# The fourth channel tile of a 31-tap depthwise convolution, computed by POOL and not by DVE

## The chip, the cores and the metric

The kernel runs on one core of a Trainium2 chip. Its time is the device time of one launch in microseconds (us). Before the change it is 1547.18 us, the median of three runs (1546.59 to 1549.49). Engines are named as the profile names them: PE (TensorE), DVE (VectorE), ACT (ScalarE), POOL (GpSimd), SP (SyncE). SBUF is the on-chip memory that all engines reach, PSUM the eight banks that PE writes.

## The reference

One decoder layer on 512 tokens of width 1024, in float32. The part around the change, with the rest in words:

```python
h = _rmsnorm(x, attn_norm_w[l])
proj = h @ w_in[l]
# group A: four DeltaNet heads; q, k, v through a 4-tap causal conv and SiLU, L2 norm of q and k,
# chunked delta rule (a 64x64 unit triangular solve per chunk and head), gated by z
# group B: the Conformer convolution
cf = proj[..., OFF_CF:]
u = cf[..., :CF_CH] * jax.nn.sigmoid(cf[..., CF_CH:])
u = _causal_dwconv(u, cf_dw_w[l]) + cf_dw_b[l]     # width 31, 512 channels, each by itself
u = jax.nn.silu(_layernorm(u, cf_ln_w[l], cf_ln_b[l]))
mix = jnp.concatenate([out_a, u], axis=-1)
x = x + mix @ w_out[l]
x = x + _moe(...)                                  # top 4 of 32 experts, every expert's weights are read
```

## The kernel before, in words

The order of every engine's work is written out by hand; engines meet only at semaphores, and each engine does its own list in that order. The kernel has three stages.

**Projection and DeltaNet preparation (to about 300 us).** The loop `for s in range(NT + 1)` goes over 24 projection tiles of 128 rows by 512 tokens: eight of the Conformer group (two per channel tile: value and gate), twelve of q, k, v (three per head), four of z. PE computes tile `s`; DVE and ACT work on tile `s - 1` and earlier. From `s = 12` on, the triangular solve of one head is woven into every three tiles: 16 steps per head, in which PE and DVE alternate. A level of it is: PE's product into `bank5` (L1583), DVE's masking out of PSUM (L1030, `level`), PE's second product into `bank7` (L1589), DVE's subtraction (L1035) and block transpose (L1039, `level_x`). Four heads follow one another, one each 44.38 us.

**The 31-tap convolution.** Each channel tile `j` (0 to 3) has 128 channels on the partitions and 512 tokens along them. Its gated input `ubuf[:, j]` is written by DVE's `cf_value(j)` (L956), which raises `proj_dve`. Its taps are 31 DVE instructions on the accumulator `cacc[:, j]`: the first is a TENSOR_SCALAR (L970), the 30 others one SCALAR_TENSOR_TENSOR each (L974: `ubuf` shifted by `k`, times the tap's weight, plus `cacc`). Every tap waits for the one before (`own.settle()`). The taps are a counter, `tap_at`: where DVE's list says `tap(n)`, the next `n` taps of the 124 stand, as long as their tile is ready. So they lie between all other steps of DVE, tile 0 first, and the last tile's 31 taps are those from 213.89 to 293.89 us. After a tile's last tap `cacc_ready` is raised; PE's `conf_mean` (L1622), after the first step of the recurrence, waits for four of them.

**POOL in this stage** squares q and k of each head (`square`, L491, 128x512, after `silu_ready`), and masks the two decay matrices of a head at its start (`mask_decays`, L496 and L498, after ACT's exponentials). PE's sum over a square is L1540. Between these POOL waits.

**The rest.** From 300 us: the recurrence over chunks, LayerNorm of the convolution's result, output projection (L1690), router; then 32 visits to experts, with the weights (12 MB each) streamed by SP's queue. SP's first weight loads wait for `proj_done` of all tiles (L379), for `op_done` (L384) and for `xn_ready` (L386), the later ones for the buffers that PE gives back.

## Time and profile before

| what | value |
|---|---|
| median of three runs | 1547.18 us |
| the profiled execution | 1547.54 us |
| its span in the trace | 1545.4 us |
| PE busy over the span | 1383.5 us (90%) |
| DVE busy over the span | 585.8 us (38%) |
| POOL busy over the span | 364.7 us (24%) |
| DVE L974, the convolution's taps | 120 instructions, 91.9 us |
| POOL L491, squares | 8 instructions, mean 1307 ns |
| POOL L496 and L498, masks | 8 instructions, mean 1321 and 1386 ns |

The shares are means over stages that have different limits, so the profile is read by stretches. A row of a timeline gives the start and the length of an instruction (or of several of the same line in one row, with "x" and their number), and in brackets how long its engine had been idle before it and what ended that idle time. A row of the chain of waits gives a start, the part of the path that this piece takes, and its engine and line; where pieces overlap, only the part that the end depends on is counted.

### The profile page before, as it was taken

What the parts mean: (1) busy time and instruction counts of PE and PEld (TensorE: products, weight loads), DVE (VectorE), ACT (ScalarE), POOL (GpSimd) and SP (SyncE); (2) the same over time, 40 slices, a digit from 0 to 9 for tenths busy, and PEclk for the clock granted to TensorE, in tenths of its full rate; (3) what the DMA queues carried; (4) which work ended last, traced back from release to release, by engine and by line L of the source; (5) the groups of instructions that cost most, each with busy time, mean ns of one, the idle gap of its engine ahead of it and who ended that gap; (6) DMA issues with size and microseconds to landing.
All of it is one profiled execution on the core that took longest, in us unless ns stands there. A gap on an engine that the chain in (4) does not pass through costs nothing.

```text
span 1545.4 us, 33728 instructions
## 1 busy us (share of the span) xinstructions
PE 1383.5 (90%) x13158; PEld 643.1 (42%) x13159; DVE 585.8 (38%) x1327; ACT 301.4 (20%) x563; POOL 364.7 (24%) x421
## 2 busy tenths in 40 slices
PE   6998889879758999999999999989999988889982
PEld 2444555555323444434444443533334433334441
DVE  2688888653443222322223222223222223222231
ACT  3113233131201112211212111221112121112122
POOL 5001111010021222332232232323223223222232
PEclk9999999979868999999999999999999999999995
DMA  9212000310267999999999999999999999999994
GB/s 306 75 55 68 15 28 1 113 52 18 105 247 265 349 369 385 404 407 396 410 400 408 408 392 407 401 408 409 406 398 404 409 408 397 408 408 405 408 353 144
DMA packets 110260, 457.74 MB, mean 296 GB/s; under 512 B 15140, under 2 KB 36132, under 8 KB 77430
## 3 DMA queue, kind: packets, MB, share of 16 engines
q1 hardware_dynamic: 86566, 427.88, 69.4%
q0 software_dynamic: 20592, 27.68, 7.6%
q10 hardware_dynamic: 3072, 1.76, 0.4%
q8 instruction: 21, 0.34, 0.1%
q14 instruction: 9, 0.07, 0.0%
HBM read 439.05 MB, written 18.22 MB: 296 GB/s over the span
## 4 chain that ended last, share of the span: by engine, by line
PE 64%; DMA 17%; DVE 11%; SPq 3%; ACT 2%; issue 2%; POOL 0%; DVEq 0%; ACTq 0%; POOLq 0%
PE bank L1828 29%; DMA ring<-in_w_gate_up_dram 16%; PE bank L1870 15%; PE bank L1523 5%; PE bank L1690 4%; PE bank L1896 3%; DVE dslots L974 2%; PE bank L1800 2%; SPq L370 2%; DVE qkbuf L998 1%; SPq L375 1%; PE bank L1589 1%; PE bank L1789 1%; PE bank L1518 1%; DMA rows<-in_x_dram 1%
## 5 line engine op out<-in xcount | busy, mean ns | idle before, releaser
L1828 PE MATMUL bank<-ring,wq 128*32 128x512 f32 x5184 | 587.0, 606 | 40.7 <-DMA ring<-in_w_gate_up_dram 38.5
L1828 PEld LDWEIGHTS bank<-ring,wq 128*32 128x32 f32 x5184 | 163.5, 112 | 414.1 <-issue 413.5
L1870 PE MATMUL bank<-dslots,intra 128*32 128x256 f32 x5056 | 301.7, 381 | 4.3 <-issue 2.1
L1870 PEld LDWEIGHTS bank<-dslots,intra 128*32 128x32 f32 x5056 | 168.1, 110 | 118.3 <-issue 30.6
L857 ACT ACTIVATE wq<-bank 128x512 f32<-128x512 f32 x128 | 66.2, 604 | 628.0 <-PE bank L1828 628.0
L541 POOL DMA_INDIRECT acc_rows<-rows,idx_out x83 | 154.1, 1856 | 45.8 <-POOL idx_out L531 25.6
L1406 DVE TENSOR_TENSOR intra<-bank,small 128x256 f32<-128x256 f32 x128 | 45.4, 418 | 293.7 <-PE bank L1896 261.5
L1523 PE MATMUL bank<-hbuf,ring 128*128 128x512 f32 x320 | 147.2, 601 | 0.0
L1331 DVE TENSOR_TENSOR small<-consts,bank 128x4 f32<-128x4 f32 x34 | 5.4, 159 | 326.3 <-PE bank L1789 326.3
L531 POOL COPY idx_in<-idx 128x4 int32 (+1 forms) x34 | 6.3, 186 | 450.2 <-PE bank L1800 387.9
L536 POOL DMA_INDIRECT wq<-xn_rows,idx_in x88 | 88.2, 1002 | 45.5 <-POOL idx_in L531 27.5
L974 DVE SCALAR_TENSOR_TENSOR dslots<-dslots,small 128x512 f32<-128x512 f32 x120 | 91.9, 765 | 2.7
L1523 PEld LDWEIGHTS bank<-hbuf,ring 128*128 128x128 f32 x320 | 58.6, 194 | 58.5 <-issue 58.4
L1413 DVE TENSOR_TENSOR zrows<-bank,small 128x256 f32<-128x256 f32 x128 | 45.4, 418 | 98.9 <-PE bank L1896 97.6
L871 ACT ACTIVATE zrows<-intra 128x1024 f32<-128x1024 f32 x32 | 33.9, 1059 | 208.6 <-DVE intra L1410 208.6
L1896 PE MATMUL bank<-consts,wq 128*128 128x128 f32 x512 | 71.7, 284 | 2.7 <-DVEq L1409 1.6
L548 POOL DMA_DIRECT2D spare<-in_gdn_dt_bias_dram x93 | 69.9, 857 | 0.2 <-issue 0.2
L1896 PEld LDWEIGHTS bank<-consts,wq 128*128 128x128 f32 x512 | 56.4, 143 | 28.9 <-issue 25.5
L531 POOL COPY idx_out<-idx 128x4 int32 (+1 forms) x32 | 5.9, 186 | 240.7 <-ACT rows L865 240.7
L1690 PE MATMUL bank<-ring,dslots 128*128 128x512 f32 x128 | 59.3, 613 | 2.8 <-DVE dslots L1155 2.8
L865 ACT ACTIVATE rows<-bank,small 128x256 f32<-128x256 f32 x128 | 50.2, 475 | 51.7 <-PE bank L1870 51.7
L1800 PE MATMUL bank<-consts,wq 128*128 128x128 f32 x264 | 36.9, 284 | 10.7 <-DMA wq<-xn_rows,idx_in 9.4
(274 smaller groups left out, 1067.5 us busy)
## 6 DMA issues: line engine op xcount, KB each, us to landing
ring<-in_w_gate_up_dram SPq DMA_DIRECT2D x256, 1024.0 KB
dslots<-in_w_down_dram SPq DMA_DIRECT2D x124, 1024.0 KB
ring<-in_w_in_dram SPq DMA_DIRECT2D x12, 1024.0 KB
ring<-in_w_out_dram SPq DMA_DIRECT2D x4, 1024.0 KB
ring<-in_w_down_dram SPq DMA_DIRECT2D x4, 1024.0 KB
rows<-in_x_dram SPq DMA_DIRECT2D x4, 512.0 KB, 7.5
hbuf<-in_x_dram SPq DMA_DIRECT2D x4, 512.0 KB, 5.0
xn_rows<-convbuf POOLq DMA_DIRECT2D x4, 512.0 KB, 3.9
```

The costliest lines, as they stand in the source:

```text
L536: pool.indirect_dma_start(out=xg[:, g, :], out_offset=None, in_=xn_q, in_offset=bass.IndirectOffsetOnAxis(ap=idx_in[:, g:g + 1], axis=0), ...
L541: pool.indirect_dma_start(out=acc_q, out_offset=bass.IndirectOffsetOnAxis(ap=idx_out[:, g:g + 1], axis=0), in_=yb[:, g, :], in_offset=None ...
L548: pool.dma_start(spare[0:1, k * H:(k + 1) * H], gdn_dt_bias[0:1, :]).then_inc(done, 16)
L857: A(hid[:, g, :], bank[g][:, :], ACT.Copy).then_inc(hid_ready, 1)
L865: ins = A(yb[:, g, :], bank[4 + g // 2][:, (g % 2) * QD:(g % 2 + 1) * QD], ACT.Copy, scale=gates[:, bass.ds(stage * GROUPS + g, 1)])
L974: own.mark(V.scalar_tensor_tensor(out=cacc[:, j, :], in0=ubuf[:, j, k:k + SEQ], scalar=PT[:, j, k:k + 1], in1=cacc[:, j, :], op0=ALU.mult, ...
L1523: ins = M(bank_of(s)[:, :], unit_ap(u)[:, c, half * P:(half + 1) * P], hT[:, c, :], start=(c == 0), stop=(c == KC - 1))
L1690: ins = M(pair[half][:, :], lhs, w, start=(kc == 0), stop=(kc == KC - 1))
L1800: ins = TR(b[:, c:c + P], xg[:, g, hh * P:(hh + 1) * P], ident)
L1828: ins = M(bank[g][GROUP * j:GROUP * (j + 1), :], xT[:, g, c % 2, (c // 2) * GROUP:(c // 2 + 1) * GROUP], w[:, :, j * QD:(j + 1) * QD], sta ...
L1870: ins = M(b[GROUP * j:GROUP * (j + 1), col:col + QD], actT[:, g, c % 2, (c // 2) * GROUP:(c // 2 + 1) * GROUP], w[:, cc, j * QD:(j + 1) * QD],
L1896: ins = TR(bank[6 + g // 2][:, c:c + P], hid[:, g, half * QD + hh * P:half * QD + (hh + 1) * P], ident)
```

## The change

A constant `POOL_TILES = 1` is added. DVE's tap counter ends after three tiles. POOL gets a counter of its own over the 31 taps of tile 3. POOL has no instruction in this kernel that multiplies by a column and adds a tensor, so each tap but the first becomes two instructions: a TENSOR_SCALAR that writes the product to a new 128x512 buffer `tap`, and a TENSOR_TENSOR that adds it to `cacc[:, 3]`; each waits for the one before. That is 31 TENSOR_SCALAR and 30 TENSOR_TENSOR, all with SBUF operands. POOL's loop goes over the slots `s = 8` to 24: two taps behind each square, three in a slot without one.

```diff
+        tap = view(dslots, o0, SEQ)
+        o0 += SEQ
...
+        POOL_TILES = 1
...
+            tap_at = [0]
+
+            def taps(n):
+
+                for _ in range(n):
+                    j, k = divmod(tap_at[0], TAPS)
+                    j += CT - POOL_TILES
+                    if j >= CT:
+                        return
+                    if k == 0:
+                        pool.wait_ge(proj_dve, j + 1)
+                        own.mark(nc.gpsimd.tensor_scalar(cacc[:, j, :], ubuf[:, j, 0:SEQ], PT[:, j, 0:1],
+                                                         PT[:, j, TAPS:TAPS + 1], ALU.mult, ALU.add))
+                    else:
+                        own.settle()
+                        own.mark(nc.gpsimd.tensor_scalar(tap, ubuf[:, j, k:k + SEQ], PT[:, j, k:k + 1],
+                                                         None, ALU.mult))
+                        own.settle()
+                        own.mark(nc.gpsimd.tensor_tensor(cacc[:, j, :], cacc[:, j, :], tap, ALU.add))
+                    tap_at[0] += 1
+                    if k == TAPS - 1:
+                        own.settle()
+                        pool.sem_inc(cacc_ready, 1)
+
             pool.wait_ge(ga_ready, 1)
+            pool.wait_ge(params_ready, 1)
             for s in range(Q0, NT + 1):
...
                 i = s - 1 - Q0
                 if 0 <= i < 3 * H and i % 3 < 2:
                     square(*divmod(i, 3))
+                    taps(2)
+                else:
+                    taps(3)
+            taps(POOL_TILES * TAPS)
...
-                    if j > j_max or j >= CT:
+                    if j > j_max or j >= CT - POOL_TILES:
                         return
...
-            while tap_at[0] < CT * TAPS:
+            while tap_at[0] < (CT - POOL_TILES) * TAPS:
                 taps(1, CT)
```

**POOL's list.** Before, from the end of its set-up; L491 is a square, L496 and L498 mask the decays:

```order
L481 MEMSET dslots 128x4x30
L491 TENSOR_TENSOR sqbuf<-qkbuf 128x512 x2
L496 TENSOR_TENSOR dslots<-dslots,consts 128x512
L498 TENSOR_TENSOR dslots<-dslots,consts 128x512
L491 TENSOR_TENSOR sqbuf<-qkbuf 128x512 x2
```

After, from the masks of the first head on (now L499 and L501; a square is L494, a tap L518 and L521):

```order
L499 TENSOR_TENSOR dslots<-dslots,consts 128x512
L501 TENSOR_TENSOR dslots<-dslots,consts 128x512
L494 TENSOR_TENSOR sqbuf<-qkbuf 128x512
L518 TENSOR_SCALAR dslots<-dslots,small 128x512
L521 TENSOR_TENSOR dslots<-dslots 128x512
L518 TENSOR_SCALAR dslots<-dslots,small 128x512
L521 TENSOR_TENSOR dslots<-dslots 128x512
L494 TENSOR_TENSOR sqbuf<-qkbuf 128x512
L518 TENSOR_SCALAR dslots<-dslots,small 128x512
L521 TENSOR_TENSOR dslots<-dslots 128x512
```

Two taps stand behind the first square of a head; behind the second square follow five, of which the last two rows are the first, and then the next head's masks. Ten taps stand ahead of the first head's masks, seven in each of the heads 0, 1 and 2, and none in head 3.

**DVE's list in head 2**, from the third level of the solve to the fifth. Before (L974 is a tap, L1025 the scaling of k by its norm, L998 three taps of the 4-wide convolution):

```order
L1030 TENSOR_TENSOR dslots<-bank,consts 128x512
L974 SCALAR_TENSOR_TENSOR dslots<-dslots,small 128x512
L1025 SCALAR_TENSOR_TENSOR qkbuf<-qkbuf,sqbuf 128x512
L974 SCALAR_TENSOR_TENSOR dslots<-dslots,small 128x512 x3
L1035 TENSOR_TENSOR dslots<-dslots,bank 128x512
L1039 STREAM_TRANSPOSE dslots<-dslots 128x512
L995 TENSOR_SCALAR vbuf<-convbuf,small 128x512
L998 SCALAR_TENSOR_TENSOR vbuf<-convbuf,small,vbuf 128x512 x3
```

After:

```order
L1062 TENSOR_TENSOR dslots<-bank,consts 128x512
L1057 SCALAR_TENSOR_TENSOR qkbuf<-qkbuf,sqbuf 128x512
L1067 TENSOR_TENSOR dslots<-dslots,bank 128x512
L1071 STREAM_TRANSPOSE dslots<-dslots 128x512
L1027 TENSOR_SCALAR vbuf<-convbuf,small 128x512
L1030 SCALAR_TENSOR_TENSOR vbuf<-convbuf,small,vbuf 128x512 x3
```

The four taps of this place are gone (the lines have moved by 32). DVE's list up to 213.89 us of the old timeline is the same as before; behind it the 31 taps of tile 3 are left out wherever they stood: 3 at the end of head 1, 13 in head 2, 15 in head 3.

## Rows read from the trace of the kernel before

**Rows 1.** The page's slices: DVE's busy tenths in 40 slices of the span
```profile
DVE  2688888653443222322223222223222223222231
```

**Rows 2.** Busy time by stretch (start:end, us, then busy per engine, clock, DMA)
```profile
90.00:128.00 38.00, 34.10 (x90) 16.15 (x89) 33.67 (x47) 11.35 (x14) 2.89 (x2) 0.97 0.17 56
172.00:216.00 44.00, 38.29 (x179) 23.02 (x178) 37.75 (x60) 14.14 (x20) 5.03 (x4) 1.00 0.06 17
260.00:300.00 40.00, 36.39 (x180) 22.74 (x179) 31.74 (x50) 5.46 (x12) 3.11 (x2) 1.00 0.08 27
```

**Rows 3.** The chain of waits, 101 to 104 us (start, us, engine and line)
```profile
101.45 1.42 DVE dslots L974
...
102.90 0.76 DVE dslots L974
```

**Rows 4.** Timeline of POOL: a square under DVE's taps, another without
```profile
100.91 1.41 POOL L491 TENSOR_TENSOR sqbuf<-qkbuf 128x512 f32<-128x512 f32 x1 [76.71 <-DVE qkbuf L1016]
...
350.48 1.04 POOL L519 TENSOR_TENSOR dslots<-dslots 128x512 f32<-128x512 f32 x1 [17.89 <-ACT dslots L762]
```

**Rows 5.** Timeline at 310 us: DVE's L1164 beside the last of five POOL instructions
```profile
310.51 4.18 DVE L1164 SCALAR_TENSOR_TENSOR zrows<-zrows,dslots 128x512 f32<-128x512 f32 x4
...
312.06 1.48 POOL L519 TENSOR_TENSOR dslots<-dslots 128x512 f32<-128x512 f32 x1
```

**Rows 6.** Timeline at 231 us: one square, and DVE beside it
```profile
231.37 0.69 DVE L1030 TENSOR_TENSOR dslots<-bank,consts 128x512 f32<-128x512 f32 x1
231.97 0.67 DVE L995 TENSOR_SCALAR qkbuf<-convbuf,small 128x512 f32<-128x512 f32 x1
...
230.87 1.48 POOL L491 TENSOR_TENSOR sqbuf<-qkbuf 128x512 f32<-128x512 f32 x1 [10.02 <-DVE qkbuf L1016]
```

**Rows 7.** Groups of instructions on POOL, 0 to 17 us (busy us, mean ns)
```profile
L440 POOL MEMSET intra<- 128x1024 f32 x1 | 0.9, 942 | 0.0
...
L431 POOL MEMSET consts<- 128x128 f32 x1 | 0.2, 206 | 0.0
```

**Rows 8.** Timeline of DVE and PE in head 1, 197 to 208 us
```profile
197.65 0.74 DVE L974 SCALAR_TENSOR_TENSOR dslots<-dslots,small 128x512 f32<-128x512 f32 x1
198.31 0.69 DVE L1025 SCALAR_TENSOR_TENSOR qkbuf<-qkbuf,sqbuf 128x512 f32<-128x512 f32 x1
198.91 2.33 DVE L974 SCALAR_TENSOR_TENSOR dslots<-dslots,small 128x512 f32<-128x512 f32 x3
201.15 0.68 DVE L1035 TENSOR_TENSOR dslots<-dslots,bank 128x512 f32<-128x512 f32 x1
...
202.99 2.33 DVE L998 SCALAR_TENSOR_TENSOR vbuf<-convbuf,small,vbuf 128x512 f32<-128x512 f32 x3
...
207.23 0.69 DVE L1035 TENSOR_TENSOR dslots<-dslots,bank 128x512 f32<-128x512 f32 x1 [0.65 <-PE bank L1589]
...
197.88 1.13 PE L1589 MATMUL bank<-dslots 128*128 128x128 f32 x8
```

**Rows 9.** Timeline ahead of head 0: waits of DVE and of PE
```profile
96.52 0.49 DVE L995 TENSOR_SCALAR qkbuf<-convbuf,small 128x512 f32<-128x512 f32 x1 [0.79 <-ACT convbuf L676]
...
125.53 1.63 PE L1557 MATMUL bank<-qkbuf 128*128 128x128 f32 x8 [3.90 <-DVE qkbuf L1025]
```

**Rows 10.** Timeline of DVE and PE in head 3, 262 to 287 us
```profile
262.27 2.44 DVE L974 SCALAR_TENSOR_TENSOR dslots<-dslots,small 128x512 f32<-128x512 f32 x2
...
282.82 3.11 DVE L974 SCALAR_TENSOR_TENSOR dslots<-dslots,small 128x512 f32<-128x512 f32 x4
285.84 0.68 DVE L1035 TENSOR_TENSOR dslots<-dslots,bank 128x512 f32<-128x512 f32 x1
...
283.05 1.13 PE L1589 MATMUL bank<-dslots 128*128 128x128 f32 x8
...
286.58 1.16 PE L1583 MATMUL bank<-dslots 128*128 128x128 f32 x8 [1.54 <-DVE dslots L1035]
```

**Rows 11.** Waits of SP's own queue (us in total, times, longest)
```profile
SPq L370 <- PE bank L1690: 108.9, 1, 108.9
```

## The prediction

> **What bounds the kernel now.** I read the slices first. DVE is six to eight tenths busy in slices 2 to 8 and near two tenths behind them [rows 1]: the change touches 54 to 300 us, where DVE is the fullest engine beside PE. By stretch DVE is busy 33.67 of 38 us ahead of the heads, 37.75 of 44 us in head 1 and 31.74 of 40 us in head 3, and POOL 2.89, 5.03 and 3.11 us [rows 2]. POOL has the time; the question is who pays for its use. Then the waits: at 96.52 us DVE has waited 0.79 us for PE's tile, and from there to PE's wait of 3.90 us at 125.53, which DVE's norm ends, DVE's list sets the pace [rows 9]. Inside a head DVE and PE alternate: what DVE does between a PE product and its own L1035 counts only as far as it outlasts the product. Everything behind 300 us hangs on this stage through events: SP's queue sits 108.9 us ahead of one weight load until the output projection is done [rows 11]. So a shift at 300 us reaches the end one for one, and I add it whole.
>
> **What POOL and DVE do to each other.** Two taps on DVE's chain, 1.4 us apart, take 1.42 and 0.76 us [rows 3]. The long one lies under a POOL square, which itself takes 1.41 us, against 1.04 us for the same operation with DVE away [rows 4]. At 310 us four DVE instructions with two SBUF inputs take 4.18 us, where the taps take 0.76 each, and the POOL instruction among them 1.48 [rows 5]. That is turn taking: one POOL instruction, one DVE instruction, never both. A DVE instruction that reads PSUM (L1030) keeps its 0.69 us under a POOL square, while the TENSOR_SCALAR behind it is stretched from 0.49 to 0.67 [rows 6, 9]. So a POOL addition costs a DVE tap in its way 1.42 - 0.76 = 0.66 us, and nothing when DVE reads PSUM or waits.
>
> The Trainium skill ("SBUF — State Buffer", section "SBUF: two separate sides") says that DVE and GpSimd share one pair of ports under an exclusive lock, which a DVE instruction with two SBUF inputs takes against a GpSimd instruction that reads SBUF, and that the loser blocks. By that rule, the rows above agree, and it speaks against this change: the taps moved read SBUF, and so do their neighbours on DVE.
>
> POOL's product has no row. It reads one tensor. Its length is bounded below by a POOL instruction that only writes: 206 ns for 128 columns and 942 for 1024 [rows 7], so 0.82 ns a column and 0.52 us for 512; and above by the two-input 1.04 us [rows 4]. I take 0.75 us, near the middle. It holds DVE up by its own length less what the addition's 0.66 us leaves over from 1.04, so 0.75 - 0.38 = 0.37 us (bounds 0.14 and 0.66).
>
> "GPSIMD Engine Reference" of the Trainium skill (section 3.1) puts a body of one input near one cycle an element and tensor_tensor at 2.6, which by my estimate from it makes the product about 0.6 us. The sum below would then be 3.5 us smaller.
>
> **The cost, place by place** (addition 0.66, product 0.37).
> Ahead of head 0: ten taps, 9 additions and 10 products. DVE does taps, 4-wide convolutions and norms there, nearly all with two SBUF inputs or in the way as L995 is, so I let all meet: 9 x 0.66 + 10 x 0.37 = 9.6 us. DVE's wait of 0.79 us [rows 9] swallows that much, a wait for ACT another 0.5. Left: 8.3 us, all on DVE's path.
> Heads 0 and 1: seven POOL taps each. Two lie behind the first square, where DVE has three L998 (the same as those at 202.99 [rows 8]): product, addition, product, 1.4 us. The other five start behind the second square and meet the five instructions from 197.65 to 201.15 us [rows 8], about half of them additions: 2.6 us. A little (0.2) at single taps. 4.2 us a head, 8.4 for both. The DVE instructions between (L1030, L1035 from PSUM) let the rest of POOL's pass.
> Head 2: the first group costs 1.4 again. DVE's own taps are gone there, so the second group runs on under the next L995 and three L998: two additions and two products, 2.1 us. 3.5 us.
> Together 8.3 + 8.4 + 3.5 = 20.2 us.
> POOL's own duties: a tap in the crowd is 1.42 + about 1.1 us, so two are 5 us. Between a head's two squares DVE's list has L995, three L998, L1035, L1039, a tap, L1030 and L1016, some 7 us by the lengths in [rows 6, 8], so the second square is not late. The five taps behind it are 12 us, and the masks of the next head stand behind five levels of the solve. POOL is busy 5.03 of 44 us in a head [rows 2] and would be 22 to 23. The last tap is done in head 2, a whole head ahead of `conf_mean`. The added wait on `params_ready` is long met.
>
> **The gain.** The 31 taps that leave DVE are 23.6 us of its time at 0.76, but most stand in the shadow of PE. The four behind a head's last L1035: hidden, PE's next products and the broadcast of the next head come in a row. The single ones before an L1035 that waits (such as the one ahead of 207.23, wait 0.65 [rows 8]) or before an L1030: hidden. What counts in head 2: the tap behind L1016, 0.66 us by the distance from 197.65 to 198.31; and the four around L1025. L1035 begins at 201.15, PE's L1589 was over at 197.88 + 1.13 = 199.01 [rows 8]: 2.1 us. With 0.1 at the hidden ones, 2.8 us. (With POOL in the way L1025 may itself be stretched by 0.6; the slack behind it holds that.) What is late next there is PE.
> Head 3 has no POOL taps. At its start two taps take 2.44 us where 1.5 would do [rows 10]: they lie under the masks, and hold these up in turn; without them the masks and the step behind come some 1.2 us sooner (between 0.9, the stretch alone, and 1.7). The tap behind L1009: 0.66. The four at 282.82: L1035 begins at 285.84, and PE had done at 283.05 + 1.13; PE then stood idle for 1.54 us, which is what can be had [rows 10]. Two more at 287 are hidden by PE's projection matmuls. 3.4 us.
> Gain 6.2 us; its bounds are nothing and, if every tap had been on the path, 24.
>
> **The sum.** 1547.5 (profiled execution, 2.1 us of it outside the span) + 20.2 - 6.2 = 1561.5 us. The median of the runs shown is 0.4 us below that execution, so I say 1561.
>
> **The rivals.**
> A. Only the additions block; a one-input product slips by. For it: no row shows a one-input POOL instruction against DVE. Against it: the lone 1-input DVE L995 is itself held up by POOL, so one input is no pass. Ahead of head 0: 5.9 - 1.3 = 4.6; heads 0 and 1: 0.7 + 1.65 + 0.1 each, 4.9; head 2: 2.0. 11.5 - 6.2 = 5.3: 1552.5 us.
> B. The product is as long as the addition and costs 0.66 too. Then 19 x 0.66 - 1.3 = 11.2; heads 0 and 1 8 x 0.66 + 0.2 and, as POOL's five taps now last 14 us, two more meetings with the L998 of 202.99, 6.8 each; head 2 4.7. 29.5 - 6.2 = 23.3: 1570.5 us.
> C, the other side: faster. One mechanism: in heads 0 to 2 POOL's instructions fall into DVE's PSUM-reading stretches and waits, and ahead of head 0 into its waits, and the gain of 6.2 us stays. For it: L1030 at 231.37 is untouched [rows 6]. It decides once fewer than 31% of the meetings that I count take place (6.2 of 20.2). With a tenth of them: 2 - 6.2: 1543 us. Against it: ahead of the heads DVE is 89% busy with the kind that is held up, and that part alone costs 8.3.
> D. Cost and gain cancel within 0.2%: the meetings are at a third. 1547 us.
>
> **How the numbers follow.** The forecast (both block, product near 0.75) 0.52, A 0.18, B 0.16, C 0.09, D 0.05. 0.2% is 3.1 us, about what a measurement of this kernel tells from no change. C gives faster 0.09; D and a small part of A same 0.06; the rest slower 0.85. The likeliest case's own range is 1556 to 1567. For 8 in 10 I leave out C, half of D and the far ends: from 1549 to 1573. The upper end takes in B and some half-speed clock of PE, which will wait longer than now ahead of 125.53 and between the levels.
>
> **What would show each step.** Right: DVE taps (now L1006) with a mean near 1.1 us between 90 and 128 us, POOL additions (L521) at 1.4 to 1.5 us against 1.04; head 0 beginning about 8 us later; heads 0 and 1 at 48 to 49 us each in place of 44.4; head 2 within 1 us of before; head 3 3 us shorter; the recurrence beginning at about 313 us in place of 299, and the experts' stage unchanged in length. POOL products between 0.5 and 1.06 us by themselves, each row of them with DVE's two-input instructions stretched beside it. Wrong: taps of 0.75 us under POOL products (A); squares or masks late, with PE's L1540 waiting for POOL longer than before (POOL too slow, beyond B); heads of 44 us or less (C).

## The result and the profile after

The changed kernel takes 1566.62 us, the median of four runs (1566.20 to 1569.15), against 1547.42 us before (1546.59 to 1549.49, four runs). The ratio is 1.0122, with a 95% interval of 1.0108 to 1.0136: 19.2 us slower. The forecast was 1561 us, 14 us slower. The sign was as forecast and the time is inside the range, and the mechanism held in the main: DVE's instructions that read SBUF are held up by POOL's that read it. Several terms of the working were mis-sized; the largest of them, the stall at an addition, was too small, and PE's clock, which the sum left out, took 1.5 us in head 2.

The page of the changed kernel, first its line of the engines, then groups of instructions (line, engine, operation, names and shapes, count; busy us, mean ns):

```profile
PE 1386.9 (89%) x13158; PEld 647.3 (41%) x13159; DVE 593.0 (38%) x1296; ACT 301.1 (19%) x563; POOL 459.9 (29%) x482
...
L1006 DVE SCALAR_TENSOR_TENSOR dslots<-dslots,small 128x512 f32<-128x512 f32 x90 | 78.2, 869 | 2.3
...
L518 POOL TENSOR_SCALAR dslots<-dslots,small 128x512 f32<-128x512 f32 x30 | 55.4, 1848 | 2.2
```

DVE executes 31 instructions fewer, and is busy for 7 us more (593.0 against 585.8). The 90 taps left on it take 869 ns each, where the 120 of before took 765. POOL is busy for 95 us more, and 55.4 of these are the products, 1.85 us each. That is the first number which the prediction had wrong: it took 0.75.

By stretches of the heads, the same view as [rows 2] (start:end, length; busy us of PE, PEld, DVE, ACT and POOL with counts; clock, DMA share, GB/s). The bounds are the last `cf_value`, the starts of the four heads and that of the recurrence:

```profile
86.50:135.00 48.50, 36.03 (x90) 16.98 (x89) 45.19 (x47) 11.34 (x14) 33.84 (x21) 0.90 0.13 44
135.00:183.80 48.80, 38.14 (x169) 22.36 (x169) 43.86 (x61) 14.13 (x20) 28.13 (x18) 0.96 0.14 44
183.80:232.70 48.90, 40.56 (x182) 24.16 (x181) 41.81 (x57) 14.13 (x20) 28.14 (x18) 0.97 0.06 18
232.70:279.10 46.40, 40.07 (x181) 24.51 (x181) 33.22 (x47) 14.13 (x20) 25.96 (x18) 0.96 0.01 5
279.10:315.90 36.80, 35.55 (x176) 22.52 (x176) 21.18 (x35) 5.77 (x11) 2.69 (x2) 1.00 0.09 33
```

Of the kernel before, the stretch ahead of head 0 and heads 1 to 3:

```profile
89.60:127.60 38.00, 34.10 (x90) 16.15 (x89) 33.63 (x46) 11.37 (x15) 2.89 (x2) 0.98 0.17 56
...
172.00:216.40 44.40, 38.69 (x181) 23.37 (x180) 37.79 (x61) 14.14 (x20) 5.03 (x4) 1.00 0.06 20
216.40:260.70 44.30, 38.59 (x181) 23.34 (x180) 37.84 (x60) 14.15 (x20) 5.03 (x4) 1.00 0.01 5
260.70:300.40 39.70, 36.09 (x175) 22.32 (x175) 31.73 (x49) 5.72 (x11) 3.11 (x2) 1.00 0.09 29
```

Ahead of head 0, DVE does the same list in 45.19 us in place of 33.63. That is 11.6 us more; the stretch is 10.5 longer, so its waits swallowed 1.1. In head 1 DVE has 4 instructions fewer (57 for 61), and 4.0 us more of busy time. In head 2, where 13 taps are gone from its list, its busy time is only 4.6 us less, and the head is longer all the same. Only head 3, where POOL does no taps, is shorter.

How one engine holds up the other is read from the chain of waits behind POOL's first square. The changed kernel, 100 to 107 us (start, the part of the path, engine and line; L1006 is a tap):

```profile
100.29 1.42 DVE dslots L1006
...
101.74 1.07 DVE dslots L1006
...
102.83 0.76 DVE dslots L1006
...
103.62 1.65 DVE dslots L1006
...
105.29 1.07 DVE dslots L1006
...
107.14 1.42 DVE qkbuf L1027
```

and POOL's timeline over the same time:

```profile
99.67 1.48 POOL L494 TENSOR_TENSOR sqbuf<-qkbuf 128x512 f32<-128x512 f32 x1 [4.11 <-DVE qkbuf L1048]
101.14 1.99 POOL L518 TENSOR_SCALAR dslots<-dslots,small 128x512 f32<-128x512 f32 x1
103.22 1.49 POOL L521 TENSOR_TENSOR dslots<-dslots 128x512 f32<-128x512 f32 x1
104.81 1.88 POOL L518 TENSOR_SCALAR dslots<-dslots,small 128x512 f32<-128x512 f32 x1
106.77 1.49 POOL L521 TENSOR_TENSOR dslots<-dslots 128x512 f32<-128x512 f32 x1
```

A DVE tap takes 0.76 us if nothing is in its way. Under the square it is 1.42 (as in [rows 3]), at a product 1.07, and at an addition 1.65. So a product costs DVE 0.31 us, an addition 0.89. Two products start 104.81 - 101.14 = 3.67 us apart, and in that time DVE does one tap of 1.07, one of 0.76 and one of 1.65: three taps, 1.2 us held up. The product is long (1.88 to 1.99 us), yet it stops DVE only once and for a short time; a second tap runs beside it at full speed. Length and stall are two different things here. The two long taps end alike, 0.56 us behind the POOL instruction (101.71 for 101.15, 105.27 for 104.71); but the square was done 0.86 us after the tap's start and the addition 1.09, and that is the difference between 0.66 and 0.89.

### The profile page after: what moved, and what is told of

It is laid out like the page before. It is cut to its first block, busy times and chain, and to the rows that moved or that the text cites. A ratio compares the mean times of both kernels' runs of the same rounds, so it can differ in the third digit from the quotient of the medians.

```text
span 1564.8 us, 33758 instructions
## 1 busy us (share of the span) xinstructions
PE 1386.9 (89%) x13158; PEld 647.3 (41%) x13159; DVE 593.0 (38%) x1296; ACT 301.1 (19%) x563; POOL 459.9 (29%) x482
## 4 chain that ended last, share of the span: by engine, by line
PE 64%; DMA 14%; DVE 12%; SPq 6%; issue 2%; ACT 2%; POOL 0%; another core or an unknown queue 0%; DVEq 0%; ACTq 0%; POOLq 0%
PE bank L1860 28%; PE bank L1902 15%; DMA ring<-in_w_gate_up_dram 12%; PE bank L1555 4%; PE bank L1722 4%; SPq L378 3%; PE bank L1928 3%; SPq L373 3%; DVE dslots L1006 2%; PE bank L1550 2%; PE bank L1832 2%; DVE qkbuf L1030 1%; PE bank L1621 1%; PE bank L1615 1%; PE bank L1821 1%
## 5 line engine op out<-in xcount | busy, mean ns | idle before, releaser
L1555 PE MATMUL bank<-hbuf,ring 128*128 128x512 f32 x320 | 149.6, 609 | 0.0
L1555 PEld LDWEIGHTS bank<-hbuf,ring 128*128 128x128 f32 x320 | 59.2, 196 | 59.6 <-issue 59.5
L1006 DVE SCALAR_TENSOR_TENSOR dslots<-dslots,small 128x512 f32<-128x512 f32 x90 | 78.2, 869 | 2.3
L1928 PE MATMUL bank<-consts,wq 128*128 128x128 f32 x512 | 71.7, 284 | 2.7 <-DVEq L1441 1.6
L518 POOL TENSOR_SCALAR dslots<-dslots,small 128x512 f32<-128x512 f32 x30 | 55.4, 1848 | 2.2
```

Of the source, the lines that this page charges most:

```text
L518: own.mark(nc.gpsimd.tensor_scalar(tap, ubuf[:, j, k:k + SEQ], PT[:, j, k:k + 1], None, ALU.mult))
L1006: own.mark(V.scalar_tensor_tensor(out=cacc[:, j, :], in0=ubuf[:, j, k:k + SEQ], scalar=PT[:, j, k:k + 1], in1=cacc[:, j, :], op0=ALU.mult, ...
L1555: ins = M(bank_of(s)[:, :], unit_ap(u)[:, c, half * P:(half + 1) * P], hT[:, c, :], start=(c == 0), stop=(c == KC - 1))
L1928: ins = TR(bank[6 + g // 2][:, c:c + P], hid[:, g, half * QD + hh * P:half * QD + (hh + 1) * P], ident)
```

## Experiments

For the comparisons I use the distances between the starts of six instructions that each kernel executes in the same order: the last `cf_value` (L988 of the changed kernel), the first subtraction of each head (L1078, four times), and the copy of the recurrence's first state (L1206); behind them stands the first instruction that reads `conf_mean` (L1165). The table gives each distance less that of before, in us, from one profiled execution each. "Sum" adds the five stretches. Where nothing was changed, the distances agree within 0.02 us in nearly all cases. Where the same work gives different distances, PE's clock is behind most of it, as said below the table.

| kernel | ahead of head 0 | head 0 | head 1 | head 2 | head 3 | sum | `conf_mean` |
|---|---|---|---|---|---|---|---|
| before, absolute | 37.98 | 44.35 | 44.38 | 44.38 | 39.71 | 210.80 | 4.57 |
| the change | +10.54 | +4.50 | +4.50 | +2.02 | -2.94 | +18.6 | +1.65 |
| gain only | 0.00 | -0.01 | -0.02 | -2.57 | -2.94 | -5.5 | +0.01 |
| cost only | +10.53 | +5.16 | +4.49 | +4.52 | -0.02 | +24.7 | +0.01 |
| additions only | +7.63 | +6.14 | +6.49 | +0.46 | -2.94 | +17.8 | +0.01 |
| products only | +1.83 | +1.15 | +2.35 | -1.65 | -2.94 | +0.7 | +1.70 |
| two-operation product | +9.35 | +6.64 | +6.72 | +2.93 | -2.94 | +22.7 | +1.65 |
| writes only | +0.33 | +1.47 | -0.02 | -2.09 | -2.94 | -3.2 | +0.01 |
| POOL from head 0 on | -0.01 | +4.01 | +4.79 | +0.55 | -2.18 | +7.2 | +0.01 |
| DVE's taps spread | -0.02 | -2.11 | -2.12 | -2.10 | -1.62 | -8.0 | +1.65 |
| spread, ten taps on POOL | -4.99 | -2.10 | -2.11 | -2.10 | +2.24 | -9.1 | +1.65 |

Four of the kernels leave out part of tile 3's taps, so that the later stages work on other data. In all four the stretch from the router to the end, the experts' stage, is 20 to 22 us longer (20.5, 22.2, 20.6 and 20.3 us, in the order of the sections below), whatever POOL did before. For these four the whole times say nothing of the change, and only the table is compared.

**PE's clock in these distances.** In every kernel PE's granted clock stands at its lower level, 1.2 of 2.4 GHz, for some short stretches. Where DVE is late anyway this costs nothing: in head 1 of the change the clock fell behind PE's wait of 3.68 us at 216.60 us, the next four L1555 took 3.17 us for 1.88, and DVE was later still. Where DVE waits for PE, it costs. Head 2 of the change and head 2 of "POOL from head 0 on" hold the same work, with the same wait of PE for DVE in it, 2.38 us, and their instructions on DVE keep the same distances up to this wait. Behind it only the change has the lower clock (the stretch by its busy times, with the clock third from the end, and PE's next product of the solve):

```profile
268.00:272.00 4.00, 4.00 (x16) 2.83 (x15) 2.23 (x4) 3.16 (x4) 3.73 (x4) 0.57 0.00 0
...
269.97 1.91 PE L1615 MATMUL bank<-dslots 128*128 128x128 f32 x8
```

The same stretch of "POOL from head 0 on", where that product takes 1.16 us:

```profile
258.00:262.00 4.00, 3.68 (x20) 2.57 (x21) 2.65 (x5) 3.94 (x5) 3.82 (x3) 1.00 0.00 0
```

DVE then waits for PE, and head 2 ends at +2.02 in the change and at +0.55 in the other: 1.47 us of the change's head 2 are the clock. What decides whether the clock falls behind such a wait is open. Followed instruction by instruction in the same way, the lower clock makes up 1.0 us of head 0 and 2.7 us of head 1 with additions only, 1.0 us of head 1 with products only, 1.0 and 1.1 us of heads 0 and 1 with the two-operation product, and nothing of heads 0 and 1 of the change. In head 0 of the cost-only kernel it makes DVE wait 1.35 us for 0.23; DVE then misses an addition that it meets in the change (0.65 us for 1.74), its next wait is 0.6 us longer, and 0.66 us is left.

### The gain by itself

DVE does three tiles. POOL does only the first tap of tile 3; the 30 others are left out of the result.

```diff
-                    if k == TAPS - 1:
+                    if k == 0:
                         own.settle()
                         pool.sem_inc(cacc_ready, 1)
+                        tap_at[0] = TAPS
```

> DVE does three tiles as in the changed kernel, and POOL does only the first tap of tile 3; its other 30 taps are left out. This shows the gain by itself. Theory (the prediction's): most of DVE's taps stand in PE's shadow, so removing 31 of them (24 us of DVE) gives back only about 6 us: about 1541 us, head 2 at 41.6 us and head 3 at 36.5, ahead of head 0 nothing. Rival: the gain is much larger (10 to 24 us, 1523 to 1537 us) and the collisions cost that much more than 20 us. Second rival: something after 300 us takes part of it back, the shift at 305 us being larger than that of the end.

Measured: 1563.55 us (1548.80 before), with the experts' stage 20.5 us longer. Up to the recurrence it is 5.5 us shorter than before: 2.57 in head 2, 2.94 in head 3, and nothing anywhere else. Of the 23.6 us of DVE time that were taken away, 18 had been hidden. The gain of 6.2 us was judged nearly right, 0.2 too large in head 2 and 0.5 in head 3.

### The cost by itself

POOL does its 31 taps into an accumulator of its own, which nobody uses, and DVE does all 124.

```diff
-        tap = view(dslots, o0, SEQ)
+        tap, pacc = zr[:, 2, :], zr[:, 3, :]
...
-                        own.mark(nc.gpsimd.tensor_tensor(cacc[:, j, :], cacc[:, j, :], tap, ALU.add))
+                        own.mark(nc.gpsimd.tensor_tensor(pacc, pacc, tap, ALU.add))
...
-                    if j > j_max or j >= CT - POOL_TILES:
+                    if j > j_max or j >= CT:
```

> DVE does all 124 taps as before, and POOL does its 31 taps as well, into an accumulator of its own that nobody reads (its buffers lie in the later rows of z, and DVE waits for POOL's last tap before it writes them). This shows the cost by itself. Theory: the taps on POOL cost 10 us ahead of head 0, 4.5 us in heads 0 and 1 each as in the changed kernel, and in head 2 the same 4.5, since DVE's taps are back: about 24 us, 1571 us. Rival (the cost comes from POOL being late with squares and masks): the same total, but with PE's wait for the square and DVE's wait for the masks longer, and DVE's instructions at their old lengths.

Measured: 1570.43 us (1567.76 to 1572.29), ratio 1.0142 [1.0121, 1.0163]. The cost is 24.7 us up to the recurrence. Cost and gain add up: 24.7 - 5.5 = 19.2, against 18.6 of the change itself. Ahead of head 0 it is 10.53 against 10.54. Ahead of head 0 and in heads 0 and 1 there is no gain to subtract, and in head 3 no cost. In head 2 both act, and that they add up there too (4.52 - 2.57 = 1.95, against 2.02) is luck: 1.47 of the 2.02 are PE's clock. Without it POOL's taps cost 0.55 + 2.57 = 3.1 us in head 2 when DVE's own taps are gone, and 4.5 when they are there. The cost as a whole is more than four times the gain.

### Additions only

The 30 products are left out; POOL adds the cleared `tap` to `cacc[:, 3]` 30 times.

```diff
                         own.settle()
-                        own.mark(nc.gpsimd.tensor_scalar(tap, ubuf[:, j, k:k + SEQ], PT[:, j, k:k + 1],
-                                                         None, ALU.mult))
-                        own.settle()
                         own.mark(nc.gpsimd.tensor_tensor(cacc[:, j, :], cacc[:, j, :], tap, ALU.add))
```

> The changed kernel with POOL's 30 products left out (it adds a constant buffer 30 times, written once). In the changed kernel's trace a DVE tap under an addition is stretched by 0.88 us and one under a product by 0.31. Theory (each instruction holds DVE for its own share): ahead of head 0 9 x 0.66 to 0.88 = 6 to 8 us remain, heads 0 and 1 about 3 each; total 1547 + 13 - 6 = 1552 to 1556 us. Rival (the product, the longest POOL instruction at 1.88 us, makes most of the cost): 1547 us or less.

Measured: 1587.22 us, with the experts' stage 22.2 us longer. Ahead of head 0 it is +7.63 us, as expected, and in heads 0 and 1 +6.14 and +6.49, twice what was expected. The additions alone make a head longer than additions and products do together. The timeline of DVE and POOL in the kernel with additions only, head 0 (L519 an addition, L1004 a tap of DVE, L1055 its norm, L1065 the solve's subtraction):

```profile
159.56 7.63 POOL L519 TENSOR_TENSOR dslots<-dslots 128x512 f32<-128x512 f32 x5
...
163.25 1.15 DVE L1004 SCALAR_TENSOR_TENSOR dslots<-dslots,small 128x512 f32<-128x512 f32 x1
...
164.32 1.75 DVE L1055 SCALAR_TENSOR_TENSOR qkbuf<-qkbuf,sqbuf 128x512 f32<-128x512 f32 x1
...
169.24 0.68 DVE L1065 TENSOR_TENSOR dslots<-dslots,bank 128x512 f32<-128x512 f32 x1
```

The same place of the changed kernel, head 1:

```profile
210.70 1.17 DVE L1006 SCALAR_TENSOR_TENSOR dslots<-dslots,small 128x512 f32<-128x512 f32 x1
...
215.87 0.67 DVE L1067 TENSOR_TENSOR dslots<-dslots,bank 128x512 f32<-128x512 f32 x1
...
208.41 1.56 POOL L518 TENSOR_SCALAR dslots<-dslots,small 128x512 f32<-128x512 f32 x1
...
224.41 1.27 POOL L521 TENSOR_TENSOR dslots<-dslots 128x512 f32<-128x512 f32 x1
```

This is the run that PE waits for: tap, norm, three taps, subtraction. From its start to the subtraction it takes 201.15 - 197.65 = 3.50 us before [rows 8], 215.87 - 210.70 = 5.17 with the change (in head 0 as well), and 169.24 - 163.25 = 5.99 with additions only, in head 0. With additions alone, the five of them follow one another within 7.63 us, and three lie in this run. With products between them the five taps stretch over 17.3 us (208.41 to 225.68), and three of the additions come behind the subtraction. So what a POOL instruction costs depends on the place on which it falls. The heads as wholes don't show this alone: in head 1 of the additions-only kernel only two additions meet the run, which takes 4.97 us, and without the clock's 1.0 and 2.7 us its heads 0 and 1 would be 5.1 and 3.8 us longer than before, 0.6 more and 0.7 less than the change's 4.5.

### Products only

The additions are left out; POOL writes 30 products.

```diff
-                        own.settle()
-                        own.mark(nc.gpsimd.tensor_tensor(cacc[:, j, :], cacc[:, j, :], tap, ALU.add))
                     tap_at[0] += 1
```

> The changed kernel with POOL's 30 additions left out. Theory: a product holds DVE 0.31 us: 10 x 0.31 = 3 us ahead of head 0 and 1 us in each head, less the gain of 6: about 1546 us, and the product 1.88 us long in the crowd and 1.56 by itself. Rival (cost goes with POOL's busy time, of which the products are more than half): 1556 us.

Measured: 1569.25 us, with the experts' stage 20.6 us longer. Ahead of head 0 the ten products cost 1.83 us. Its chain of waits behind the first square (L1004 a tap of DVE):

```profile
101.85 1.07 DVE dslots L1004
...
102.95 0.76 DVE dslots L1004
...
103.73 1.07 DVE dslots L1004
```

1.07 and 0.76 alternate, and the next tap takes 0.76 again: a product stops every second tap for 0.31 us. Ten of them give 3.1 us, and the waits ahead of head 0 swallow 1.3 of it. That answers rival A: the product does not slip by, but it is the cheaper part by far. It also answers rival B: the product is longer than the addition, 1.9 against 1.4 us, and costs a third of it. Of head 1's +2.35 us, 1.0 is PE's clock.

### A shorter product

The product with two operations, times the weight plus 0.0, in place of one. Nothing else differs.

```diff
                         own.mark(nc.gpsimd.tensor_scalar(tap, ubuf[:, j, k:k + SEQ], PT[:, j, k:k + 1],
-                                                         None, ALU.mult))
+                                                         0.0, ALU.mult, ALU.add))
```

> The changed kernel with POOL's product written with two operations (times the weight, plus 0.0) in place of one. The only two-operation TENSOR_SCALAR of the changed kernel took 1.07 us, the 30 with one operation 1.56 to 1.99. Expected: 1.1 us here too. Theory (what counts is how many of POOL's instructions meet DVE's chain where DVE sets the pace, not how long POOL is busy): POOL's taps come closer together, so more additions fall into the one stretch of a head where DVE is late, as with additions alone (6.1 and 6.5 us a head): not faster than the change, 1566 to 1572 us. Rival (cost goes with POOL's busy time, about 20 us less): 1556 to 1560 us.

Measured: 1572.57 us (1570.24 to 1574.35), ratio 1.0142 [1.0114, 1.0171]. Groups of instructions on POOL of this kernel (busy us, mean ns):

```profile
L521 POOL TENSOR_TENSOR dslots<-dslots 128x512 f32<-128x512 f32 x30 | 46.3, 1542 | 2.5
L518 POOL TENSOR_SCALAR dslots<-dslots,small 128x512 f32<-128x512 f32 x30 | 28.4, 946 | 2.2
```

and of its timeline in head 1 the ends of the run of above and one of POOL's products:

```profile
215.00 0.74 DVE L1006 SCALAR_TENSOR_TENSOR dslots<-dslots,small 128x512 f32<-128x512 f32 x1
...
221.21 0.67 DVE L1067 TENSOR_TENSOR dslots<-dslots,bank 128x512 f32<-128x512 f32 x1
...
211.88 0.69 POOL L518 TENSOR_SCALAR dslots<-dslots,small 128x512 f32<-128x512 f32 x1
```

The product falls from 1848 to 946 ns, POOL is busy 22.5 us less (437.4 against 459.9), and the stage is 4.1 us longer than with the long product (22.7 against 18.6). The starts say the same of the product's length: by itself it is followed by its addition after 0.78 us, the long one after 1.64. The additions grow from 1405 to 1542 ns in the mean: more of them meet DVE. Ahead of head 0, where POOL's ten taps all meet DVE in either kernel, the shorter product does save 1.2 us; in heads 0 and 1 it costs 2.1 and 2.2 us, since more of the five taps behind the second square now lie in the run that PE waits for: it takes 221.21 - 215.00 = 6.21 us, against 5.17 with the long product and 3.50 without POOL. DVE's stalls make 1.2 us of each of the two; the other 1.0 comes behind the run, where PE has waited 4.72 us, its clock falls, and DVE waits for it. A faster POOL made the stage longer. The whole times don't separate the two kernels: the intervals of their ratios to the kernel before overlap.

### Writes only

Products and additions are both replaced by POOL MEMSETs of `tap`, so tile 3 keeps only its first tap.

```diff
-                        own.mark(nc.gpsimd.tensor_scalar(tap, ubuf[:, j, k:k + SEQ], PT[:, j, k:k + 1],
-                                                         None, ALU.mult))
+                        own.mark(nc.gpsimd.memset(tap, 0.0))
                         own.settle()
-                        own.mark(nc.gpsimd.tensor_tensor(cacc[:, j, :], cacc[:, j, :], tap, ALU.add))
+                        own.mark(nc.gpsimd.memset(tap, 1.0))
```

> The changed kernel with POOL's products and additions replaced by as many MEMSETs of the buffer tap, so tile 3 has one tap only: POOL writes SBUF and reads none. Theory (the two engines take turns at reading): DVE's taps keep 0.75 us, and the stage up to conf_center is as long as with no POOL taps at all, 5.5 us shorter than before. Rival (any POOL instruction on SBUF, or POOL's semaphores, holds DVE up): ahead of head 0 several us longer. Only the time up to conf_center is compared, since the layer's later data differ.

Measured: 1565.74 us, with the experts' stage 20.3 us longer. Groups of this kernel from 88 to 126 us, DVE's taps and POOL's writes:

```profile
L1005 DVE SCALAR_TENSOR_TENSOR dslots<-dslots,small 128x512 f32<-128x512 f32 x27 | 22.0, 814 | 0.7
...
L518 POOL MEMSET dslots<- 128x512 f32 x9 | 4.9, 546 | 0.4
```

The taps' mean is 814 ns beside 18 of POOL's writes, against 803 of before for the same stretch, 1037 with the change. Beside a write each tap takes 0.75 us, as before; the mean is higher by one tap that meets POOL's first instruction of tile 3, which still reads. As many POOL instructions, to the same buffer, behind the same waits, and DVE's taps are untouched: it is POOL's reading of SBUF that holds up DVE's instructions with two SBUF inputs, not its issue, its semaphores or its writing.

The Trainium skill's page "SBUF — State Buffer" (section "SBUF: two separate sides") gives the condition, for a DVE instruction with two SBUF inputs, as a GpSimd instruction that reads SBUF. By that rule the writes let the taps pass and both products and additions block them; this pair of kernels agrees, with +0.33 us against +10.5 us.

The 0.33 us ahead of head 0 are not the taps' either. They are one TENSOR_SCALAR of DVE, beside a write:

```profile
115.43 0.73 POOL L518 MEMSET dslots<- 128x512 f32 x1
...
115.62 0.82 DVE L1026 TENSOR_SCALAR vbuf<-convbuf,small 128x512 f32<-128x512 f32 x1
```

It takes 0.82 us here and 0.48 before. So DVE's TENSOR_SCALAR, which has one SBUF tensor as input, can be held up by POOL's writing alone. The same instruction behind the first square of a head takes 1.12 us for 0.67 in head 0 and 1.34 in head 2, where it is 0.88 in the gain-only kernel; in head 1 it keeps its 0.66 us, and the write beside it takes 0.80 in place of 0.52.

Head 0 is 1.47 us longer in this kernel: 0.45 of it is that TENSOR_SCALAR, and 1.01 PE's clock. PE waits 2.0 us for the subtraction in both kernels (up to 156.62 us here, 157.51 before). Behind it the granted clock of PE is 1.00 before; here PE is at half of it for some 3 us (windows of 4 us from 154 and 158: 0.89 and 0.68), and at the next subtraction DVE waits 1.66 us for PE in place of 0.65. What made the clock fall in the one and not in the other is not shown.

### No POOL taps ahead of head 0

POOL's taps begin in head 0: seven in each of the heads 0, 1 and 2, and ten in head 3.

```diff
-                    taps(2)
+                    taps(2 if s >= Q0 + 4 else 0)
                 else:
-                    taps(3)
+                    taps(3 if s >= Q0 + 4 else 0)
```

> The changed kernel with POOL's 31 taps begun in head 0 and not ahead of it: 7 in each of heads 0 to 2 and 10 in head 3, where DVE has no taps. Theory (the cost hangs on the place): the 10.5 us ahead of head 0 are gone, heads 0 to 2 stay at +4.5, +4.5 and +2, head 3 gives up 0 to 3 of its 2.9 us: 1556 to 1559 us. Rival (31 taps cost what they cost wherever they are): 1564 us or more. Second rival: the last tap is late for conf_mean and the recurrence waits for it.

Measured: 1554.30 us (1552.27 to 1556.53, ten runs), ratio 1.0032 [1.0020, 1.0045]: still slower than before by 5.4 us, and 12.3 us better than the change by the medians. The 10.54 us ahead of head 0 are gone, to 0.01 us; the ten taps cost 0.76 us in head 3 in their place (-2.18 for -2.94). Head 3's DVE list is short of 15 taps, so it has the room. Heads 0 and 1 cost nearly what they cost in the change (4.01 and 4.79 for 4.50 and 4.50). Head 2 costs 0.55 for 2.02, with the same work, since PE's clock does not fall in it; the expectation had it at +2, and the whole came out 2 us under the expected 1556 to 1559. Ten of POOL's 31 taps carried 10.5 of the 18.6 us.

### All taps on DVE, spread over PE's shadow

The kernel before, with no tap on POOL. In one slot of each head, the three taps that stood between the norm and the subtraction are taken away. One of them goes behind `silu`, into a place where DVE waited for PE, one into the head's last slot, and one is left for the end of head 3, where DVE has little else to do.

```diff
+                first, last = 5 in steps, GDN_STEPS - 1 in steps
...
-                        jobs += [tap(1), tap(1), lambda: norm(s - 2), tap(3)]
+                        jobs += [tap(2 if last else 1), tap(1), lambda: norm(s - 2), tap(3 if last else 0)]
+                        if first:
+                            jobs[2] = lambda: (silu(p), taps(1, CT - 1))
```

> The kernel before with all 124 taps on DVE, some of them moved in DVE's list: in each head the three taps behind the norm of k go, one is put behind the second SiLU and one before the last subtraction, where DVE waits 1.3 us for PE, and four come behind the last subtraction of head 3. Theory (a tap in PE's shadow is free, one elsewhere 0.66 to 0.79 us): heads 0 to 2 lose about 2 us each and head 3 about 1.5: 1541 us, more than the whole gain of taking 31 taps off DVE (5.5 us). Rival (DVE's total of work in the stage sets its length): no change, 1548 us.

Measured: 1539.42 us (1537.26 to 1542.64, five runs), ratio 0.9930 [0.9909, 0.9951]: it beats both kernels, 9.5 us under the runs of before beside it. The timeline of DVE in head 1 (L974 a tap, L1025 the norm, L1035 the solve's subtraction):

```profile
191.66 0.69 DVE L1035 TENSOR_TENSOR dslots<-dslots,bank 128x512 f32<-128x512 f32 x1 [0.62 <-PE bank L1592]
...
194.24 0.74 DVE L974 SCALAR_TENSOR_TENSOR dslots<-dslots,small 128x512 f32<-128x512 f32 x1
194.90 0.68 DVE L1025 SCALAR_TENSOR_TENSOR qkbuf<-qkbuf,sqbuf 128x512 f32<-128x512 f32 x1
195.64 0.69 DVE L1035 TENSOR_TENSOR dslots<-dslots,bank 128x512 f32<-128x512 f32 x1
```

In [rows 8] three taps of 2.33 us stand between L1025 and L1035; here none does, and the run takes 1.40 us from tap to subtraction. A tap now stands in the wait ahead of the subtraction before it, of which 0.62 us are left. Heads 0 to 2 are 2.1 us shorter each, which is what the prediction had found as the slack between DVE and PE at this place (201.15 - 199.01), and head 3 is 1.6 shorter. That is 8.0 us up to the recurrence, more than the 5.5 of giving a tile away, since it is had in four heads in place of two, and it costs POOL nothing.

### The spread kernel, with ten taps on POOL in head 3

The last ten taps of tile 3 go to POOL in head 3 alone, with the short product and an accumulator of its own, added once by DVE. DVE has ten taps fewer ahead of head 0.

```diff
+                if s == Q0 + 4 + 3 * (H - 1):
+                    pool.wait_ge(norm_ready, 2 * H)
...
+                    for k in range(TAPS - POOL_TAPS, TAPS):
+                        first = k == TAPS - POOL_TAPS
...
-                        jobs += [tap(4), lambda: norm(s - 2), tap(3)]
+                        a, b = {Q0 + 1: (2, 2), Q0 + 2: (2, 1), Q0 + 3: (2, 2)}.get(s, (4, 3))
+                        jobs += [tap(a), lambda: norm(s - 2), tap(b)]
+                if s == NT:
+                    jobs[1] = merge
```

> The spread of the run before (DVE's taps moved into PE's shadow), and POOL takes ten taps again, but only the last ten of tile 3, in head 3 alone, where nothing of DVE's is late: an accumulator of its own in the squares' buffers, products with two operations (0.69 us alone), one DVE addition in the wait ahead of the last z tile. DVE's taps are ten fewer ahead of head 0. Theory (a POOL tap costs nothing where DVE is not the engine that is waited for, and a DVE tap ahead of head 0 costs 0.79 us): ahead of head 0 up to 7.9 us less, limited by PE's pace there, head 3 0 to 2 us longer: 1531 to 1535 us, against 1539.4 without POOL. Rival (POOL's taps hold up DVE's hidden taps in head 3 so much that these come out of the shadow, or POOL's last tap is late): 1540 us or more.

Measured: 1540.17 us (1537.91 to 1542.21, six runs), ratio 0.9948 [0.9931, 0.9965]: no better than the spread kernel. Ahead of head 0 it gains 4.99 us, though the ten taps were 7.9 us (0.79 from one start to the next), and in head 3 it gives 3.86 back (+2.24 for -1.62). The timeline of DVE in this kernel, ahead of head 0 (L1042 the norm) and in head 3 (L991 a tap):

```profile
110.32 0.69 DVE L1042 SCALAR_TENSOR_TENSOR qkbuf<-qkbuf,sqbuf 128x512 f32<-128x512 f32 x1 [1.15 <-ACT sqbuf L725]
...
262.43 2.41 DVE L991 SCALAR_TENSOR_TENSOR dslots<-dslots,small 128x512 f32<-128x512 f32 x2
```

With the taps gone, the norm comes too early and waits for ACT's factor, 1.15 us here and 1.80 at the next norm, at 119.07: what is late next there is ACT, and 2.9 of the gain go to it. In head 3 two taps take 2.41 us where two alone would take 1.5: POOL's ten lie beside them. That was the rival of the expectation, not its theory.

## Why the prediction was right or wrong

**The bound, and who pays for POOL.** Right. DVE is what the stage waits for ahead of head 0, and POOL's taps are paid for by DVE's. PE's wait at the head's start, 3.90 us in [rows 9], grew with it. The changed kernel, timeline of PE (L1057 is DVE's norm, which releases it):

```profile
132.89 2.08 PE L1589 MATMUL bank<-qkbuf 128*128 128x128 f32 x8 [9.26 <-DVE qkbuf L1057]
```

The four taps ahead of that norm, from 127.82 us on, take 4.42 us, 1.1 each, and PE stands for 9.26 us.

**The addition, 0.66 us.** Mis-sized: it is 0.89 (1.65 - 0.76) for an addition that follows a product, and this is the term that carried the miss. The 0.66 was read from the square of [rows 3], the first instruction of a train on POOL, and both kernels agree on it. An addition inside the train comes 0.23 us later to its turn and holds the tap up by so much more; why it comes later is not shown. With 9 additions that is 2.1 us ahead of head 0.

**The product, 0.75 us long and 0.37 of stall.** The length failed: it takes 1.56 us by itself (the POOL row of 208.41 above, beside DVE's reads of PSUM) and 1.88 to 1.99 beside taps, outside both bounds, since the upper one was the two-input instruction's 1.04 us and one input with one operation was taken to be no slower. The stall, 0.31, came out close to the 0.37 by luck, for it is not the product's own length less what DVE has left over. With it falls "one POOL instruction, one DVE instruction, never both": it holds for additions, but beside a product of 1.9 us the second tap runs at its full speed. The two-operation product is near the length that I had assumed, 0.69 us by itself and 0.95 in the mean, and near the 0.6 us of the estimate that stands beside the sum, but the change does not use it. "A lone product of 0.5 to 1.06 us" was the test for this step, and it missed.

**Ahead of head 0, 8.3 us.** Measured 10.54. DVE's busy time grew by 11.6, for 9.6 assumed: 9 x 0.89 + 10 x 0.31 = 11.1. The waits swallowed 1.1, for 1.3.

**Heads 0 and 1, 4.2 us each.** Measured 4.50 and 4.50. Errors offset, so that the nearness is luck. The group behind the first square costs 1.18 (three L1030 at 200.14 us take 3.51, for 2.33), for 1.4. The run ahead of the subtraction grew by 1.67 (5.17 - 3.50), for 2.6 assumed, since the long product spreads the five taps over 17 us in place of 12. What the 4.2 left out came behind the subtraction, where the prediction let the rest of POOL's instructions pass. Timeline of DVE in the changed kernel, head 1:

```profile
217.69 3.52 DVE L1030 SCALAR_TENSOR_TENSOR vbuf<-convbuf,small,vbuf 128x512 f32<-128x512 f32 x3
...
224.48 1.74 DVE L1048 SCALAR_TENSOR_TENSOR vbuf<-convbuf,vbuf 128x512 f32<-128x512 f32 x1
```

The three take 2.33 us in [rows 8], and the single one takes 0.65 before: 1.19 and 1.09 us. A wait of DVE for PE behind them gets shorter by 0.62. Together 1.18 + 1.67 + 1.19 + 1.09 - 0.62 = 4.51.

**Head 2, +0.7 net.** Measured +2.02. The term that missed is one that the sum had left out: 1.47 us are PE's clock. Without them the head is at +0.55, close to the forecast, with a cost of 3.1 for 3.5 and a gain of 2.57 for 2.8.

**Head 3, 3.4 us.** Measured 2.94, in every kernel that has neither DVE's 15 taps nor POOL's there.

**The recurrence to start at 313, everything behind it one for one.** It starts at 315.9, 15.4 us later than in the execution of before. By the five stretches it is 18.6; what lies ahead of them was 3.2 us shorter in this execution (86.47 for 89.65 us; in the other kernels it is 87.97 to 89.34). Behind it the time was not unchanged: `conf_mean` is 1.65 us longer. Timeline of PE in the changed kernel, the eight products of `conf_mean`:

```profile
317.24 4.83 PE L1657 MATMUL bank<-dslots,consts 128*128 128x512 f32 x8
```

and the stretch by its busy times (the clock is the third figure from the end):

```profile
316.00:319.50 3.50, 3.50 (x11) 2.08 (x10) 0.58 (x1) 0.96 (x2) 0.00 (x0) 0.52 0.87 309
```

The same two of the kernel before:

```profile
301.28 3.70 PE L1625 MATMUL bank<-dslots,consts 128*128 128x512 f32 x8
```

```profile
300.60:304.00 3.40, 3.40 (x14) 1.79 (x13) 0.54 (x1) 0.92 (x2) 0.00 (x0) 1.00 0.93 336
```

The clock stood at its lower level, 1.2 of 2.4 GHz, for 3.4 us from 316.1 us. The products take 1.13 us more, and the eight ahead of them (L1692, 1.60 for 1.08) 0.52, together the 1.65. PE had waited 1.24 us for ACT just ahead in both kernels, so this wait alone does not decide it. Of the ten changed kernels of the table five show it and five don't, and among those with it is the spread kernel, which has no taps on POOL; what decides is open. The prediction had put "some half-speed clock" into its upper end and not into the sum; here and in head 2 it makes 3.1 us. A further 1.4 us up to the router and 1.0 behind it were not taken apart; most other kernels show about as much (1.2 to 1.6 us up to the router, but -0.8 and -0.5 in two of them).

**Rivals.** A fell: the products do cost. B had the length right, for the product is as long as an addition or longer, and the price wrong, for it costs a third of one. C and D fell with the meetings: ahead of the heads nearly all take place. Squares and masks were not late, the last tap of POOL ended at 272.38 us, and the added wait on `params_ready` cost nothing: those went as said.

**The sum.** 20.2 of cost was 24.7 when measured by itself, 6.2 of gain was 5.5. By places, the change's 18.6 us exceed the forecast's 14.0 by 2.2 ahead of head 0, 0.3 in each of the heads 0 and 1, 1.3 in head 2 and 0.5 in head 3. That 24.7 - 5.5 = 19.2 is also the difference of the medians is chance: the five stretches give 18.6, the execution of the change reached them 3.2 us sooner than that of before, and took 4.0 us more behind them.

## What to carry to other kernels

Work moved from DVE to POOL was not free wherever POOL read SBUF while DVE's instructions with SBUF inputs were on the path; count the POOL instructions that meet such an instruction and price each by a row in which one follows another, not by the first of a train. Before moving work at all, look for where the same engine waits: here three taps a head, put where DVE waited for PE, gave 9.5 us by the medians, while the tile on another engine lost 19. An instruction's time on its own engine and what it takes from its neighbour are two numbers, and a shorter instruction can be the dearer one by where it puts the next. And match the instructions one by one before a difference between two kernels is put down to the engine that was changed: 1 to 3 us of several heads here were PE's clock.

## What the runs showed of the hardware

- POOL's TENSOR_SCALAR with one operation takes 1.56 us for 128x512 in float32 by itself; the same with two operations takes 0.69. That is 2.3 times as long for less work. Beside DVE they are 1.85 and 0.95 us in the mean.
- A long POOL product lets DVE through: it stops one tap for 0.31 us in its 1.9, and another runs beside it in 0.76. An addition of 1.5 us stops one for 0.89.
- A POOL MEMSET of 128x512 (0.52 us) does not hold DVE's two-input taps up: they take 0.75 us beside it.
- A one-input TENSOR_SCALAR of DVE is held up by POOL more than a tap at an addition: at 107.06 us of the change it takes 1.49 us, for 0.48. A MEMSET of POOL can hold it up too: 0.82 for 0.48.
- PE's clock can fall to its lower level behind a wait of 2.4 us (head 2 of the change) and stay at its upper one behind an equal wait (head 2 of "POOL from head 0 on"). It cost 1.0 to 1.7 us at a place where DVE waited for PE, and nothing where DVE was late itself.
